# The block compression of a hybrid decoder step: products as four 64x64 tiles, and gates, lambda and tables moved into its block

### Which function is being tuned?

```python
def nsa_compress(kb, w1, b1, w2):
    hid = jax.nn.gelu(jnp.einsum('bnphd,pde->bnhe', kb, w1) + b1)
    return hid @ w2
```

```python
    return jnp.exp(jnp.sum(l[0] * l[1])) - jnp.exp(jnp.sum(l[2] * l[3])) + lam_init
```

### Which lines change?

- `w1` has half the columns: for each kind and d the 64x64 matrix stands once on partitions 0 to 63 and once on 64 to 127, with no zeros beside it. POOL's two memsets and SP's wait for them go, and each of the four transfers writes whole rows.
- For each d PE issues four products of 64x64: for both halves of the partitions (the upper and the lower block of the pages) and both kinds. The kind picks the output's partitions (keys 0 to 63, values 64 to 127), the half picks the bank of PSUM, 4c + half. A chunk waits for the gelus of the chunk that had its banks before.
- ACT applies gelu to each half, both kinds at once, after the whole chunk. PE waits for both chunks' gelus ahead of the projections. `w2k`, `w2v` and `b1` have four pieces instead of eight.
- The blocks `fill` (its first call), `gates`, `lambda_scale` and `sign` go. SP issues the tables at the head of `compress`; SP, ACT and POOL wait for them and load the first chunk. The transfers of the gates and of lambda follow behind it or behind the second chunk; their arithmetic stands at the head of the lists of PE, ACT and DVE in `compress`.
- The loop over the rounds on PE is written out.

```diff
@@ project
             def load_w1():
 
-                sp.wait_ge(w1_cleared, 2)
                 for kind in range(2):
                     for half in range(2):
                         part = slice(half * HD, (half + 1) * HD)
-                        sp.dma_start(G.w1[part, kind, :, part], G.cmp_w1[kind]).then_inc(w1_in, 16)
+                        sp.dma_start(G.w1[part, kind, :, :], G.cmp_w1[kind]).then_inc(w1_in, 16)
...
-            for half in range(2):
-
-                pool.memset(G.w1[half * HD:(half + 1) * HD, :, :, (1 - half) * HD:(2 - half) * HD], 0.0).then_inc(w1_cleared, 1)
@@ compress
-def compress(nc, G):
+def compress(nc, G, tables, component):
...
+        def sample_gates(eng, odd):
+
+            for n in range(odd, NSA_H, 2):
+                for k in range(3):
+                    eng.dma_start(G.gates_s[n * TS:(n + 1) * TS, :, k],
+                                  G.z[Z_NG, n * 3 + k, ROW0:ROW0 + NS].rearrange("(b t) -> t b", t=TS)).then_inc(sample_in, 16)
 
         def load(eng, which, g, c, s):
-            eng.wait_ge(cleared, 2)
+            eng.wait_ge(filled, 16 * len(tables))
             eng.wait_ge(multiplied[c], g)
             load_pages(nc, G, eng, which, g, c, s)
+
+        def first_load(eng, which, c, s):
+            load_pages(nc, G, eng, which, 0, c, s)
...
         def _(pool):
             pool.memset(w2k[:], 0.0).then_inc(cleared, 1)
-            pool.memset(w2v[:], 0.0).then_inc(cleared, 1)
-
-            load(pool, mybir.EngineType.Pool, 0, 1, 2)
+            pool.wait_ge(filled, 16 * len(tables))
+            first_load(pool, mybir.EngineType.Pool, 0, 2)
+            first_load(pool, mybir.EngineType.Pool, 1, 2)
...
         def _(sp):
-            load(sp, mybir.EngineType.SP, 0, 1, 0)
+            for dst, src in tables:
+                sp.dma_start(dst, src).then_inc(filled, 16)
+            sp.wait_ge(filled, 16 * len(tables))
+            first_load(sp, mybir.EngineType.SP, 0, 0)
+            sp.dma_start(raw[:], G.z[Z_NG, 0:N_GATE, 0:SEQ]).then_inc(raw_in, 16)
+            sp.dma_start(l[:].rearrange("p a b d -> p (a b d)"), G.lambda_qk.rearrange("(o a) d -> o (a d)", o=1).to_broadcast([P, 4 * HD])).then_inc(l_in, 16)
+            first_load(sp, mybir.EngineType.SP, 1, 0)
+            sample_gates(sp, 0)
+            sp.wait_ge(sample_in, 16 * N_GATE)
+            sp.dma_start(G.gates_s[ROWS:P, :, :], G.gates_s[0:ROWS, :, :]).then_inc(sample_doubled, 16)
...
             def hidden(g, c, last=False):
+                pe.wait_ge(hid_done[c], g * 2)
                 for s in range(3):
                     pe.wait_ge(page_in[c][s], g * (16 * share) + (16 * share, 0, 16)[s if last else 0])
-                for kind in range(2):
-                    pe.wait_ge(hid_done[kind], g * 2 + c)
-                    for d in range(HD):
-                        mm = pe.matmul(G.ps[:, kind, 0:chunk * KVH], w1[:, kind, d, :], pages[:, c, :, kind, :, d],
-                                       start=(d == 0), stop=(d == HD - 1))
-                        if d == HD - 1 and kind == 0:
-                            mm.then_inc(hid_ready, 1)
+                for d in range(HD):
+                    for half in range(2):
+                        rows = slice(half * HD, (half + 1) * HD)
+                        for kind in range(2):
+                            mm = pe.matmul(G.ps[kind * HD:(kind + 1) * HD, 4 * c + half, 0:chunk * KVH], w1[rows, kind, d, :], pages[rows, c, :, kind, :, d],
+                                           start=(d == 0), stop=(d == HD - 1))
                 mm.then_inc(multiplied[c], 1)
 
             def project_blocks(g):
-                pe.wait_ge(hid_done[0], g * 2 + 2)
+                for c in range(2):
+                    pe.wait_ge(hid_done[c], g * 2 + 2)
                 pe.wait_ge(c_copied, g)
...
-            pe.wait_ge(weights_in, 16 * 8)
-            with pe.Fori(0, rounds - 1) as g:
+            pe.wait_ge(raw_in, 16)
+            for i in range(TILES):
+                last = pe.transpose(G.ps[:, 6, i * N_GATE:(i + 1) * N_GATE], raw[:, i * P:(i + 1) * P], G.ident[0:N_GATE, 0:N_GATE])
+            last.then_inc(gates_turned, 1)
+            pe.wait_ge(weights_in, 16 * PIECES)
+            for g in range(rounds - 1):
                 hidden(g, 0)
                 hidden(g, 1)
                 project_blocks(g)
...
         def _(act):
+            act.wait_ge(filled, 16 * len(tables))
+            first_load(act, mybir.EngineType.Activation, 0, 1)
+            act.wait_ge(cleared, 1)
+            for h in range(KVH):
+                act.dma_start(w2k[0:HD, h, h * HD:(h + 1) * HD], G.cmp_w2[0]).then_inc(weights_in, 16)
+            act.dma_start(w2v[HD:P, :], G.cmp_w2[1]).then_inc(weights_in, 16)
+            act.dma_start(b1[:], G.cmp_b1).then_inc(weights_in, 16)
+            first_load(act, mybir.EngineType.Activation, 1, 1)
+            sample_gates(act, 1)
+            act.wait_ge(stepped, 2)
+            act.activation(dots[:], dots[:], ACT.Exp).then_inc(exped, 1)
+            act.wait_ge(gates_turned, 1)
+            act.activation(G.gates_t[:], G.ps[:, 6, 0:TILES * N_GATE].rearrange("p (i n) -> p i n", i=TILES), ACT.Sigmoid).then_inc(gates_open, 1)
+            act.wait_ge(sample_doubled, 16)
+            act.activation(G.gates_s[:], G.gates_s[:], ACT.Sigmoid)
+
+            def gelu(g, c):
+                act.wait_ge(multiplied[c], g + 1)
+                act.wait_ge(c_ready, g)
+                for half in range(2):
+                    act.activation(hid[:, half, c * chunk:(c + 1) * chunk, :], G.ps[:, 4 * c + half, 0:chunk * KVH].rearrange("p (a h) -> p a h", h=KVH),
+                                   ACT.Gelu_apprx_tanh, bias=b1[:]).then_inc(hid_done[c], 1)
...
+            act.wait_ge(weights_in, 16 * PIECES)
@@ step_kernel
-                fill(nc, G, "shared", tables)
...
-                    gates(nc, G)
-                    lambda_scale(nc, G)
-                    sign(nc, G, component)
-                    compress(nc, G)
+                    compress(nc, G, list(tables), component)
```

More of the change, by code:

```diff
@@ L899, in compress @@
         w1 = G.w1
[L901 removed]
+        w2k, w2v, b1 = sb("w2k", [P, KVH, P]), sb("w2v", [P, HD]), sb("b1", [P, 1])
         pages, page_in = G.pages, G.page_in
         hid = sb("hid", [P, 2, npages, KVH])
+        raw = sb("raw", [N_GATE, SEQ])
+        l, dots = sb("l", [P, 2, 2, HD]), sb("dots", [P, 2])
         sem = sem_maker(nc, ctx, "cp")
[L905 to L909 removed]
+        filled, cleared, weights_in = sem("filled"), sem("cleared"), sem("weights_in")
+        raw_in, sample_in, sample_doubled, l_in = sem("raw_in"), sem("sample_in"), sem("sample_doubled"), sem("l_in")
+        gates_turned, gates_open, stepped, exped = sem("gates_turned"), sem("gates_open"), sem("stepped"), sem("exped")
+        multiplied, hid_done = ([sem(f"{what}{c}") for c in range(2)] for what in ("multiplied", "hid_done"))
         c_ready, c_copied = sem("c_ready"), sem("c_copied")
         block = ctx.enter_context(nc.Block())
+        PIECES = 4
+        def sample_gates(eng, odd):
[3 more added lines that the diff above has]
+                                  G.z[Z_NG, n * 3 + k, ROW0:ROW0 + NS].rearrange("(b t) -> t b", t=TS)).then_inc(sample_in, 16)
         def load(eng, which, g, c, s):
[L914 removed]
+            eng.wait_ge(filled, 16 * len(tables))
             eng.wait_ge(multiplied[c], g)
             load_pages(nc, G, eng, which, g, c, s)
+        def first_load(eng, which, c, s):
+            load_pages(nc, G, eng, which, 0, c, s)
         @block.gpsimd
@@ L959, in project_blocks @@
                     for h in range(KVH):
-                        pe.matmul(keys, w2k[:, half, h, :], hid[:, 0, :, h], start=(h == 0), stop=(h == KVH - 1))
-                pe.wait_ge(hid_done[1], g * 2 + 2)
+                        pe.matmul(keys, w2k[0:HD, h, :], hid[0:HD, half, :, h], start=(h == 0), stop=(h == KVH - 1))
                 for s in range(trio):
@@ L965, in project_blocks @@
                             last = pe.matmul(G.ps[half * PAGES:(half + 1) * PAGES, 3, s * P + h * HD:s * P + (h + 1) * HD],
-                                             hid[:, 1, s * PAGES:(s + 1) * PAGES, h], w2v[:, half, :], start=True, stop=True)
+                                             hid[HD:P, half, s * PAGES:(s + 1) * PAGES, h], w2v[HD:P, :], start=True, stop=True)
                 last.then_inc(c_ready, 1)
-            pe.wait_ge(weights_in, 16 * 8)
-            with pe.Fori(0, rounds - 1) as g:
+            pe.wait_ge(raw_in, 16)
[4 more added lines that the diff above has]
+            for g in range(rounds - 1):
                 hidden(g, 0)
@@ L979, in _ @@
         def _(act):
-            act.wait_ge(cleared, 2)
-            for kind in range(2):
-                for half in range(2):
[L983 to L998, removed]
@@ L1000, in _ @@
-            load(act, mybir.EngineType.Activation, 0, 1, 1)
```

(17 more changed lines are left out.)

6 lines of the change are left out of this document (3 added, 3 removed).

### What does the profiler show before the change?

The page is one execution under the profiler, slowest core; times in us unless marked ns, Lnnn a source line. Parts: engine busy times, 40 slices in busy tenths (PEclk is TensorE's granted clock), DMA queues, the critical chain, the costliest instruction groups (busy, mean ns, idle before and its releaser), DMA issues. The chain is left out here.

```text
span 4247.0 us, 65977 instructions
## 1 busy us (share of the span) xinstructions
PE 3621.8 (85%) x24514; PEld 3322.3 (78%) x24514; DVE 1500.9 (35%) x3250; ACT 1081.8 (25%) x2124; POOL 374.9 (9%) x507
## 2 busy tenths in 40 slices
PE   4999999948999539968888877999788399999995
PEld 3999999938999539956665655777688299999994
DVE  5333333270111010024444445555631623232335
ACT  2212121121111010014433345444422321212122
POOL 1000000021000011013232300000000300000001
PEclk7999999978999869979998979999899699999997
DMA  2111111004433363248887711000053111111111
GB/s 78 40 49 40 49 40 46 28 0 133 121 92 92 138 209 119 89 159 312 303 303 287 283 56 40 6 6 6 20 157 114 30 40 41 44 44 44 40 44 42
DMA packets 293885, 401.78 MB, mean 95 GB/s; under 512 B 50197, under 2 KB 222614, under 8 KB 293638
## 3 DMA queue, kind: packets, MB, share of 16 engines
q1 hardware_dynamic: 255654, 309.55, 22.6%
q0 software_dynamic: 24368, 79.26, 5.3%
q10 hardware_dynamic: 13680, 10.72, 0.8%
HBM read 356.17 MB, written 47.27 MB: 95 GB/s over the span
## 5 line engine op out<-in xcount | busy, mean ns | idle before, releaser
L423 PE MATMUL ps<-f_hh,f_wh 128*128 128x364 f32 x2112 | 697.0, 330 | 81.7 <-DVE f_wl L368 81.7
L423 PE MATMUL ps<-f_hl,f_wh 128*128 128x364 f32 x2112 | 696.9, 330 | 0.0
L423 PE MATMUL ps<-f_hh,f_wl 128*128 128x364 f32 x2112 | 696.5, 330 | 0.0
L423 PEld LDWEIGHTS ps<-f_hh,f_wh 128*128 128x128 f32 x2112 | 398.4, 189 | 83.0 <-issue 83.0
L423 PEld LDWEIGHTS ps<-f_hl,f_wh 128*128 128x128 f32 x2112 | 399.0, 189 | 0.0
L423 PEld LDWEIGHTS ps<-f_hh,f_wl 128*128 128x128 f32 x2112 | 398.9, 189 | 0.0
L573 PE MATMUL ps<-pj_hh,pj_wh 128*128 128x364 f32 (+1 forms) x936 | 309.0, 330 | 52.3 <-DVE pj_wl L558 52.3
L443 PE MATMUL ps<-f_uh,f_wl 128*128 128x364 f32 x1056 | 348.6, 330 | 0.0
L443 PE MATMUL ps<-f_ul,f_wh 128*128 128x364 f32 x1056 | 346.6, 328 | 0.0
L443 PE MATMUL ps<-f_uh,f_wh 128*128 128x364 f32 x1056 | 345.9, 328 | 0.0
L368 DVE TENSOR_TENSOR f_wl<-f_raw,f_wh 128x1024 fp32r<-128x1024 f32 x132 | 157.2, 1220 | 506.0 <-ACT f_wh L342 484.6
(11 more groups left out here) (360 smaller groups left out, 5620.3 us busy)
## 6 DMA issues: line engine op xcount, KB each, us to landing
dpage<-cache_diff_kv SPq DMA_DIRECT2D x256, 512.0 KB, 7.4
f_raw<-ffn_w SPq DMA_DIRECT2D x132, 512.0 KB, 4.2
npage<-cache_nsa_kv POOLq DMA_DIRECT2D x256, 128.0 KB, 5.7
z_scratch<-pj_z POOLq DMA_DIRECT2D x38, 546.0 KB
pj_raw<-w_in SPq DMA_DIRECT2D x38, 512.0 KB, 4.2
pages<-cache_nsa_kv SPq DMA_DIRECT2D x96, 128.0 KB, 4.2
pages<-cache_nsa_kv POOLq DMA_DIRECT2D x80, 128.0 KB, 5.5
pages<-cache_nsa_kv ACTq DMA_DIRECT2D x80, 128.0 KB, 5.2
```

The lines of the kernel that those rows point to most:

```text
L423: last = pe.matmul(G.ps[:, s + c, 0:CH], w[a][:, j % 3, k * P:(k + 1) * P], h[b][:, k, c * CH:(c + 1) * CH], start=(k == 0 and n == 0), st ...
```

### How fast was the old version?

| | us |
|---|---|
| median of three runs (4253.44 to 4258.2) | 4256.79 |
| the profiled execution's own time (span) | 4247.0 |
| PE busy | 3621.8 (85%) |
| DVE busy | 1500.9 (35%) |
| ACT busy | 1081.8 (25%) |
| POOL busy | 374.9 (9%) |
| products of the compression (L948), PE busy | 257.0 |

### What was expected?

PE alone was taken to bound the compression (262.9 us from first product to last copy). Products less tail 124, plus front 17.5, less page waits 3, saves 138: span 4247.0 to 4109, plus 9.8 gives 4119 us; range 4105 to 4205.

### What happened to the run time?

New time over old: 0.9767, so faster.

The changed kernel takes 4156.5 us (median of four runs, 4149.6 to 4166.5), beside 4257.5 for the kernel before on the same chip: a ratio of 0.9767, 95% interval 0.9751 to 0.9782. The gain is 101 us where 138 were forecast; the time forecast was 4119. Direction and range held, the size of the main term did not. In what follows "products" are counted as the profile records them, two for each f32 product, and "four" are one recorded product of each of the four tiles.

What follows compares the result with a forecast made beforehand.

Steps and rivals of the forecast that it cites:

- Part 1: Compression's products as 64x64 tiles: four run at once in 166.6 ns, H becomes 21.3 us, six chunks save 128 us.
- H: PE's time for the products of one chunk in the compression: 42.6 us before, 21.3 us forecast.
- rival A: Compression's weight loads go one at a time: 222 ns for four, H 28.4, 4162 us; worst case 4201; chance 0.19.
- Rival B: Compression's tiles give nothing, row halves taking turns or kinds sharing reads: 333 ns for four, H 42.6, 4244 us; chance 0.13.
- Rival C: Compression's four streams run one after the other: 666 ns for four, H 85.3, 4500 us, slower than before; chance 0.06.
- Rival D: Page loads become the bound: a load grows from 23.5 to 27 us, 14 us late instead of 3, 4130 us; chance 0.06.
- Part 2: Tail of a compression round: projections wait for both gelus, 3.1 us instead of 1.6, 4.5 us lost in three rounds.
- Part 3: Blocks in front of the compression removed: first product at 1554 instead of 1571.56, 17.5 us saved (15.5 to 20.5).
- those 5.1 us: Time before the change from the end of cp_b's (bias) issue to the first product; 2 to 3 us claimed to be hidden.
- Part 4: Page loads against the faster PE: buffer free 24.4 us ahead of need, load 23.5 us; 3 us lost (0 to 14).
- Part 5: Load of w1 without zero blocks, two memsets fewer, ahead of the compression's products: worth 0, no loss either.
- The 9.8 us: Difference between the profiled span of 4247.0 us and the timed median of 4256.8, carried over into the forecast.

Runs made afterwards that it cites:

- the shifts of 4 and 16 bytes: Changed kernel with the second kind's sum over d started one position (4 bytes) or four positions (16 bytes) on: 4145.9 and 4133.6 us.
- the weights first: Changed kernel with the compression's second weights and bias issued ahead of ACT's page loads: 4155.2 us, ratio 0.9768.
- the last run: Changed kernel with shift of 32 positions, second weights ahead of pages, gates' transposes, small transfers and sigmoids moved behind first round and last page loads: 4121.8 us, ratio 0.9699.

### Why was the prediction right and wrong, point by point?

**Part 1, products: the mechanism right, its price wrong.** Four tiles do run together, loads and all. The step that failed is the choice of 166.6 ns as "nearest row": the burst of the earlier trace rows has neighbours in memory as its stream, and four such streams say nothing of two strided ones on the same partitions. The prediction had written down that this was not in the trace, and then took the end of the bounds at which it costs nothing. It cost 52 ns of every 218: H is 27.9 instead of 21.3, and six chunks lose 39 us. The other terms' errors nearly cancel (4 us too much in front, 3 too little for the pages, 1.5 for the tail), so that is the whole difference between forecast and result. With the collision taken away H is 21.25 (half of 42.50), the term as forecast, and the time 4124.7 in one run. The columns do not all lie "256 bytes from the last", as the prediction has it, but by turns 256 and 768; no term of the sum hangs on that.

That the time fell into the range is luck: the forecast's own bounds ended at 4134, and the range went on to 4205 only for rival A, whose mechanism the runs refute.

**Rival A** has the number (222 ns, 4162 us) for a reason that is false: four products in 90, 166 and 171 ns can't have their loads in one line. By the rule of the Trainium skill (TensorE: Matmul & The Clock Gate, Part 3) that was weighed beside it, the loads of tiles with the same rows would not have overlapped with running products at all, 4201 us by the prediction's working; the runs speak against that too, since 166 ns for four with two tiles on the same rows leave no room for two exposed loads of 53. A reader who had stopped at the time would have called A confirmed.

**Rival B** has the reason, "the strided streams of two kinds share the reads", and a wrong price, because it knew only all or nothing: 333 ns. The two streams together took 213 to 218, so a read each 1.1 ns, where one stream alone needs one each 1.7 (166/96). The Trainium skill (Advanced Engine Details and Errata, SBUF Cachelines) has lines of 16 bytes; the width agrees with the shifts of 4 and 16 bytes, and that it also matters who else reads at the same place is shown here by these runs alone.

**Rival C** is refuted by every run. **Rival D** was no case for the changed kernel, whose H of 27.9 leaves the load 30 us.

**Part 2, tail.** 2.6 us a round, 3.1 forecast: 1.5 us to the good in three rounds.

**Part 3, front.** 13.5 us instead of 17.5. Behind the first table the first product stood at 34.3 us; 30.2 had been forecast (1554 - 1523.78). The step that failed is "most of those 5.1 us pass under the pages": PE got the bias 11.8 us after its issue, which stood behind the first chunk's 48 page loads (16 on ACT's own queue; not 32, as the expectation for the weights first has it) and just ahead of the second chunk's, which followed on all three queues; issued ahead of all of them it was no longer waited for. And the pages were not there at 1551.7 either, but 31.0 us behind the table in the last run, some 3 us later than that. That the four transfers instead of eight would give six of these microseconds without any merging was not seen at all. The deadline of the gates' copy was missed as a time (ACT's sigmoid at 1580.13, the forecast's deadline 1576), and cost nothing, since the longer chunk ended at 1587.

**Part 4, pages.** Forecast 3 us late, measured 0, because H was longer; with the forecast's H 2.7 to 4.7 in three runs, and gaps for instructions on top. **Part 5**: no sign of a gain or a loss.

The sum with the measured terms: 86.5 + 13.5 - 0 = 100, against 101 measured. The 9.8 us "around the span" were no such thing: in the changed kernel's profiled execution the time is 1.5 above its span, so the execution shown of before was a quick one. As the sum was made on the median it did no harm.

### What carries over to other kernels?

Where tiles run side by side, look at where their streams lie, not only at how many tiles there are: two that walk through the same partitions in step, at a large stride, should lie some 16 bytes or more apart in their places, and starting the sum of one of them elsewhere is free. When the trace has no row for the resource that the gain depends on, put a price between the ends, and give the likeliest cause a middle price too, not only all or nothing. And when the time comes out as a rival said, test the rival's mechanism before believing it: here one run with another stream refuted it. Where the stages outside the change vary by 20 us between executions, compare the changed stretch in the traces before the times of single runs.

### What did the runs show of the hardware?

Two strided f32 streams on the same partitions cost 213 to 218 ns for 96 columns where their elements lie at the same place of 16 bytes, and 166 where a shift of 16, 64 or 128 bytes parts them; the colliding pace did not change with the granted clock (80 products in 4 us at 0.57 and at 1.00), that of neighbouring numbers did (60 in 2 us at 0.50, 108 at 1.00). Four 64x64 products of 96 neighbouring numbers took at most 90 ns. In that kernel PE's gaps came every 256 instructions, the blocks some 4.0 us apart (3.45 at the least), up to 6.7 beside page loads; so products that went twice as fast as at a stride of 16 bytes (90 ns against 171) shortened the compression by only 17.5 of 147.5 us. A small transfer issued between the page loads of two chunks held PE until 11.8 us after its issue.
